# 16 KB a partition moved from DMA scratch and constants to one more place for weights

**Trace summary.** One profiled execution on the slowest core, in us unless ns is written; L12 is line 12 of the kernel. 1 busy time (PEld: TensorE's weight loads), 2 busy tenths in 40 slices (PEclk: granted clock), 3 DMA queues, 4 the chain that ended last, 5 costly groups with the idle time before them and its releaser, 6 DMA issues.

```text
span 1551.4 us, 21055 instructions
## 1 busy us (share of the span) xinstructions
PE 1264.4 (81%) x8433; PEld 738.4 (48%) x8433; DVE 740.9 (48%) x1771; ACT 469.2 (30%) x1251; POOL 273.2 (18%) x287
## 2 busy tenths in 40 slices
PE   7999999999999987989999887688755555555556
PEld 7787656665555546967755453255411111111112
DVE  5544212212211116347732686575667666667454
ACT  5832111111000106446632244242323232323223
POOL 0000000000000001001000233234433333433341
PEclk9999999999999999999999998889977777778687
DMA  9448999999999996453461399999999999999996
GB/s 370 163 172 358 427 423 426 425 425 426 424 427 424 425 410 262 167 214 109 163 257 54 143 400 421 422 371 412 420 421 421 421 421 422 421 421 420 422 421 275
DMA packets 64439, 544.10 MB, mean 351 GB/s; under 512 B 6608, under 2 KB 7120, under 8 KB 12368
## 3 DMA queue, kind: packets, MB, share of 16 engines
q1 hardware_dynamic: 26016, 273.84, 43.0%
q0 software_dynamic: 38016, 268.45, 42.0%
q10 hardware_dynamic: 304, 0.39, 0.1%
HBM read 541.61 MB, written 1.05 MB: 350 GB/s over the span
## 4 chain that ended last, share of the span: by engine, by line
DMA 47%; PE 37%; DVE 5%; ACT 5%; issue 4%; POOL 1%; another core or an unknown queue 0%; DVEq 0%; SPq 0%; POOLq 0%; ACTq 0%
PE PS L197 35%; DMA AR<-in_uv,CO 26%; DMA AR<-in_w_up 17%; DMA Wk<-in_w_up 3%; DVE AR L2316 2%; PE PS L207 2%; POOL AR L2539 1%; ACT HI L186 1%; DMA AR<-in_ck 1%; ACT Wk L2211 0%; DMA XN<-in_uv,CO 0%; ACT SM L2205 0%; DMA CO<-in_const 0%; ACT Wk L1830 0%; ACT RW L2201 0%
## 5 line engine op out<-in xcount | busy, mean ns | idle before, releaser
L197 PE MATMUL PS<-AR,Wk 64*64 64x512 f32 (+4 forms) x2288 | 427.9, 720 | 200.7 <-ACT Wk L2211 188.9
L2316 DVE CUSTOM_DVE_ANT_0 AR<-AR,PS 128x1024 f32<-128x1024 f32 x210 | 255.8, 1220 | 188.2 <-DMA AR<-in_uv,CO 177.5
L197 PEld LDWEIGHTS PS<-AR,Wk 64*64 64x64 f32 (+3 forms) x2288 | 120.6, 159 | 456.2 <-ACT Wk L2211 294.9
L2539 POOL DMA_INDIRECT AR<-in_uv,CO x202 | 192.7, 954 | 317.7 <-PE PS L197 273.1
L197 PE MATMUL PS<-AR 128*64 128x256 f32 (+3 forms) x1944 | 221.6, 390 | 19.4 <-DMA AR<-in_w_up 13.0
L197 PEld LDWEIGHTS PS<-AR 128*64 128x64 f32 (+2 forms) x1944 | 137.6, 139 | 109.6 <-issue 20.0
L308 POOL TENSOR_TENSOR ST<-ST 128x2 f32<-128x2 f32 (+3 forms) x14 | 12.8, 914 | 792.6 <-DVE ST L1114 477.3
L2201 ACT ACTIVATE RW<-SM 128x2 f32<-128x2 f32 (+1 forms) x132 | 27.0, 205 | 397.9 <-DVE SM L2316 375.9
L197 PE MATMUL PS<-Wk,AR 128*128 128x128 f32 (+2 forms) x976 | 118.9, 314 | 3.4 <-DMA Wk<-in_w_up 2.1
L197 PEld LDWEIGHTS PS<-Wk,AR 128*128 128x128 f32 (+1 forms) x976 | 103.1, 182 | 35.3 <-issue 17.7
L193 DVE TENSOR_TENSOR LO<-AR,HI 128x1024 fp32r<-128x1024 f32 x76 | 89.9, 1230 | 53.3 <-ACT HI L186 53.2
(11 more groups left out here) (298 smaller groups left out, 1621.4 us busy)
## 6 DMA issues: line engine op xcount, KB each, us to landing
AR<-in_w_gate SPq DMA_DIRECT2D x28, 2048.0 KB, 14.7
AR<-in_w_up SPq DMA_DIRECT2D x27, 2048.0 KB, 14.7
AR<-in_w_down SPq DMA_DIRECT2D x27, 2048.0 KB, 14.7
AR<-in_w_in SPq DMA_DIRECT2D x14, 2048.0 KB, 9.9
Wk<-in_w_up SPq DMA_DIRECT2D x5, 2048.0 KB, 14.7
Wk<-in_w_down SPq DMA_DIRECT2D x5, 2048.0 KB, 14.7
Wk<-in_w_gate SPq DMA_DIRECT2D x4, 2048.0 KB, 14.7
AR<-in_w_pq SPq DMA_DIRECT2D x4, 2048.0 KB, 11.9
```

Source lines behind the costliest of these rows:

```text
L197: return pe.matmul(o, l, r, start=start, stop=stop, skip_group_check=True)
L2316: t = dve.tensor_tensor_reduce(r, r, P(6 if g < 128 else 2, 2), 1.0, 0.0, ALU.mult, ALU.add, DT[:, g:g + 1])
L2539: pool.indirect_dma_start(RING[k], None, uv, bass.IndirectOffsetOnAxis(ap=IDX[:, g:g + 1], axis=0)).then_inc(g_in[k], 16)
```

**Old kernel.**

| | before |
|---|---|
| median of 3 runs | 1550.83 us |
| lowest, highest | 1550.03, 1552.78 us |
| span of the profiled execution | 1551.4 us |
| TensorE busy | 1264.4 us (81%) |
| VectorE busy | 740.9 us (48%) |
| GpSimd busy | 273.2 us (18%) |
| moved by the DMA engines | 544.10 MB, mean 351 GB/s |
| share of DMA in the chain that ended last | 47% |

**Task.**

```python
def hierarchical_moe(...):                    # first block, after the mixer
    for g in range(N_GROUPS):                 # 4 groups of 8 experts, two of them chosen for a token
        h = silu(einsum('nd,edf->nef', xt, w_gate[g])) * einsum('nd,edf->nef', xt, w_up[g])
        out = out + einsum('nef,efd->nd', h * combine[:, g, :, None], w_down[g])

def compress(t, w1, w2):                      # second block: keys and values in blocks of 32
    return gelu(tb @ w1, approximate=False) @ w2

def peer_ffn(u, w_q, sub_keys, u_tab, v_tab): # second block, the last layer
    q = (xt @ w_q).reshape(T, H, 2, PEER_DKEY // 2)
    s = einsum('thcd,hcnd->thcn', q, sub_keys)
    top_s, top_i = lax.top_k(s, K)            # 16 of 128 keys, twice; then 16 of the 256 sums
    ...
    act = gelu(einsum('cd,chkd->chk', xc, u_tab[ec]), approximate=False)
    return einsum('chk,chkd->cd', gc * act, v_tab[ec])
```

**Change tried.** The scratch that the program reserves for the descriptors of GpSimd's transfers is set to 2048 bytes a partition (it was not named before). The constants lose 512 columns (bd), which are loaded later over other constants, and the table of indices TIi keeps 4 rows of keys instead of 32. The space becomes EX8, place 9, of 128 x 4096. The experts go round eight places; the piece eg0 is issued in the first mixer without a wait. The first compression piece ck0 goes to place 9 and is issued ahead of b4. Of the query weights, pq2 goes to place 9 and is issued after the second mixer's last values, and pq3 takes place 0 at the step where pq2 was issued. Place 4 joins the gathers' ring at gather 46, which gives 16 half places at the end.

```diff
--- before.py
+++ after.py
@@ -13,8 +13,9 @@
 D = 1024
-NC_CONST = dict(ident=128, tri=128, neg=128, m01=128, negu=128, neg1=128, one=128, dist=384, cmpb=128, cmpv=16,
-                bd=512, esel=64, iota=128, sel=16, pst=16, plen=16)
+NC_CONST = dict(ident=128, tri=128, neg=128, negu=128, neg1=128, m01=128, one=128, dist=384, cmpb=128, cmpv=16,
+                esel=64, iota=128, sel=16, pst=16, plen=16)
+NC_LATE = dict(bd=512)
@@ -94,6 +95,7 @@
         RW = sb("RW", [128, 2048])
+        EX8 = sb("EX8", [128, 4096])
@@ -107,8 +109,10 @@
 
+        CO_WIDTH = sum(NC_CONST.values())
         ident = co["ident"]
+        co["bd"] = CO[:, 128:640]
@@ -139,8 +143,9 @@
         LO.append(rounded("LOW", "Wk", 5120, 4096))
-        loads, ring_uses = {}, [0] * 9
-        ring = [sem(f"ring{i}") for i in range(9)]
+        LO.append(None)
+        loads, ring_uses = {}, [0] * 10
+        ring = [sem(f"ring{i}") for i in range(10)]
@@ -148,18 +153,19 @@
                                          ("in2", w_in[2]), ("out0", w_out[0]), ("out1", w_out[1]))):
-            piece(name, src, (2, 3, 0, 1, 2, 0, 1)[n], (n + 1) % 2)
+            piece(name, src, (1, 0, 2, 3, 1, 2, 3)[n], (n + 1) % 2)
+        EXPERT_SLOTS = (9, 0, 1, 2, 3, 4, 5, 6)
         for ex in range(32):
-            piece(f"eg{ex}", rows8(w_gate[ex]), (3 * ex + 2) % 7)
-            piece(f"eu{ex}", rows8(w_up[ex]), (3 * ex + 3) % 7)
-            piece(f"ed{ex}", w_down[ex].rearrange("(h p c) n -> p h (c n)", h=2, c=2), (3 * ex + 4) % 7)
+            piece(f"eg{ex}", rows8(w_gate[ex]), EXPERT_SLOTS[3 * ex % 8])
+            piece(f"eu{ex}", rows8(w_up[ex]), EXPERT_SLOTS[(3 * ex + 1) % 8])
+            piece(f"ed{ex}", w_down[ex].rearrange("(h p c) n -> p h (c n)", h=2, c=2), EXPERT_SLOTS[(3 * ex + 2) % 8])
                 ("b0", w_in2[0], 0, 0), ("b1", w_in2[1], 1, 1), ("b2", w_in2[2], 2, 0), ("b3", w_in2[3], 3, 1), ("b4", w_in2[4], 0, 0),
-                ("b5", w_in2[5], 1, 1), ("b6", w_in2[6], 2, 0), ("b7", w_in2[7], 3, 1), ("ck0", ck1[0], 0, None), ("ck1", ck1[1], 1, None),
+                ("b5", w_in2[5], 1, 1), ("b6", w_in2[6], 2, 0), ("b7", w_in2[7], 3, 1), ("ck0", ck1[0], 9, None), ("ck1", ck1[1], 0, None),
                 ("cq", w_cq[0], 0, None), ("co", rows4(w_co), 4, None), ("o20", w_out2[0], 1, None), ("pq0", w_pq[0], 5, None),
-                ("pq1", w_pq[1], 3, None), ("pq2", w_pq[2], 0, None), ("pq3", w_pq[3], 4, None)):
+                ("pq1", w_pq[1], 3, None), ("pq2", w_pq[2], 9, None), ("pq3", w_pq[3], 0, None)):
@@ -168,7 +174,7 @@
             s = loads[name][1]
-            return AR[:, s * 4096:s * 4096 + 4096] if s < 6 else (Wk[:, 4800:8896], XN[:, :], Wk[:, 5120:9216])[s - 6]
+            return AR[:, s * 4096:s * 4096 + 4096] if s < 6 else (Wk[:, 4800:8896], XN[:, :], Wk[:, 5120:9216], EX8[:, :])[s - 6]
@@ -351,16 +357,17 @@
                 load_piece(sp, name)
-            sp.dma_start(CO[:, 128:], const[:, 128:]).then_inc(ld_co, 16)
+            sp.dma_start(CO[:, 128:], const[:, 128:CO_WIDTH]).then_inc(ld_co, 16)
             sp.dma_start(WR, w_r.rearrange("p (c n) -> p c n", c=8)).then_inc(ld_wr, 16)
+            load_piece(sp, "eg0", len(load_order))
 
-            for name, step in (("eu0", "k3"), ("out0", "g1"), ("out1", "u1"), ("eg0", "v1"), ("eu1", "turn2.1"), ("ed0", "r01"),
-                               ("ed1", "r01"), ("eg1", "r11"), ("eg2", "r11")):
+            for name, step in (("eu0", "k3"), ("out0", "g1"), ("out1", "u1"), ("ed0", "v1"), ("eu2", "turn2.1"), ("eg1", "r01"),
+                               ("ed1", "r01"), ("eu1", "r11"), ("eg2", "r11")):
@@ -663,7 +670,7 @@
                 for k, name in enumerate((f"eg{ex}", f"eu{ex}", f"ed{ex}")):
-                    j = 3 * ex + k - 7
+                    j = 3 * ex + k - 8
@@ -1237,7 +1244,7 @@
         junk = AR[:, 6 * 4096 + 1024:6 * 4096 + 3072].rearrange("p (t d) -> p t d", t=2)
-        ld_mem = sem("ld_mem")
+        ld_mem, ld_bd = sem("ld_mem"), sem("ld_bd")
@@ -1245,9 +1252,11 @@
             sp.dma_start(MM, mem.rearrange("(t p) d -> p t d", p=128)).then_inc(ld_mem, 16)
+            sp.dma_start(co["bd"], const[:, CO_WIDTH:]).then_inc(ld_bd, 16)
+            load_piece(sp, "ck0", len(load_order))
             for name, step in (("b4", b_pe.at("q3")), ("b5", b_pe.at("k3")),
-                               ("b6", b_pe.at("va1")), ("b7", b_pe.at("qb3")), ("ck0", b_pe.at("kv3")), ("ck1", b_pe.at("vb1")),
-                               ("b8", b_pe.at("cmp")), ("b9", b_pe.at("cmp")), ("wa", b_pe.at("g01")), ("wb", b_pe.at("g11")),
+                               ("b6", b_pe.at("va1")), ("b7", b_pe.at("qb3")), ("ck1", b_pe.at("kv3")), ("b9", b_pe.at("vb1")),
+                               ("b8", b_pe.at("cmp")), ("wa", b_pe.at("g01")), ("wb", b_pe.at("g11")),
@@ -1583,6 +1592,7 @@
                     dve.wait_ge(*b_pe.at("spread"))
+                    dve.wait_ge(ld_bd, 16)
@@ -1745,11 +1755,11 @@
         JUNKE = AR[:, at7 + 3072:at7 + 4096]
-        b0 = Bump(CO, 128, 2000)
+        b0 = Bump(CO, 128, 1488)
         TF = b0(512, "p (a k) -> p a k", a=32)
-        TIi = b0(512, "p (a k) -> p a k", a=32).bitcast(U32)
+        TIi = b0(64, "p (a k) -> p a k", a=4).bitcast(U32)
@@ -1873,6 +1883,7 @@
             sp.dma_start(GROW, gp).then_inc(ld_gp, 16)
+            load_piece(sp, "pq2", len(load_order))
@@ -2036,12 +2047,12 @@
         def two_of(slot):
-            v = AR[:, slot * 4096:slot * 4096 + 4096] if slot < 6 else XN[:, :]
+            v = AR[:, slot * 4096:slot * 4096 + 4096] if slot < 6 else {7: XN, 9: EX8}[slot][:, :]
 
-        GROWS = {0: (2, l_pe.at("a11")), 2: (1, l_pe.at("r01")), 4: (7, l_pe.at("r11")), 62: (5, k_pe.at("q01b")), 72: (3, k_pe.at("q11b")),
-                 82: (0, k_pe.at("q21b")), 92: (4, k_pe.at("q31b"))}
+        GROWS = {0: (2, l_pe.at("a11")), 2: (1, l_pe.at("r01")), 4: (7, l_pe.at("r11")), 46: (4, k_pe.at("w1b")), 62: (5, k_pe.at("q01b")),
+                 72: (3, k_pe.at("q11b")), 82: (9, k_pe.at("q21b")), 92: (0, k_pe.at("q31b"))}
@@ -2058,7 +2069,7 @@
             free.append(place_of[g])
-        g_in = [sem(f"g_in{k}") for k in range(15)]
+        g_in = [sem(f"g_in{k}") for k in range(17)]
@@ -2076,7 +2087,7 @@
         APART = range(248, 256)
-        g_second = [sem(f"g_second{k}") for k in range(15)]
+        g_second = [sem(f"g_second{k}") for k in range(17)]
@@ -2092,9 +2103,8 @@
         def peer_sp(sp):
-            for name, step in (("pq2", k_pe.at("cq1b")), ("pq3", k_pe.at("w1b"))):
-                sp.wait_ge(*step)
-                load_piece(sp, name)
+            sp.wait_ge(*k_pe.at("cq1b"))
+            load_piece(sp, "pq3")
@@ -2278,7 +2288,7 @@
 
-        def top16(dve, src, vals, idx, rws, between):
+        def top16(dve, src, vals, idx, rws, between, places=16):
@@ -2286,7 +2296,7 @@
                 for a in rws:
-                    t = dve.max_index(idx[:, a, k:k + 8], vals[:, a, k:k + 8], src[:, a, :])
+                    t = dve.max_index(idx[:, a % places, k:k + 8], vals[:, a, k:k + 8], src[:, a, :])
@@ -2371,7 +2381,7 @@
                 at += (s1 - s0) * nb
-            dve.tensor_copy(TF[:, a0:a0 + 2 * nh, :], TIi[:, a0:a0 + 2 * nh, :]).then_inc(*own.up())
+            dve.tensor_copy(TF[:, a0:a0 + 2 * nh, :], TIi[:, a0 % 4:a0 % 4 + 2 * nh, :]).then_inc(*own.up())
@@ -2420,7 +2430,7 @@
                 dve.wait_ge(*keys_at(n))
-                top16(dve, S, TS, TIi, [a0 + 2 * half, a0 + 2 * half + 1], dots if n > 1 else nothing)
+                top16(dve, S, TS, TIi, [a0 + 2 * half, a0 + 2 * half + 1], dots if n > 1 else nothing, 4)
@@ -2431,7 +2441,7 @@
             dve.wait_ge(*l_act.at("s00" + "ab"[h]))
-            top16(dve, S, TS, TIi, [2 * h, 2 * h + 1], nothing)
+            top16(dve, S, TS, TIi, [2 * h, 2 * h + 1], nothing, 4)
@@ -2623,7 +2633,7 @@
     d["iota"] = np.broadcast_to(b, (128, 128))
-    return np.concatenate([np.asarray(d[k], np.float32).reshape(128, -1) for k in NC_CONST], 1)
+    return np.concatenate([np.asarray(d[k], np.float32).reshape(128, -1) for k in (*NC_CONST, *NC_LATE)], 1)
@@ -2686,7 +2696,7 @@
 
-    nc = bacc.Bacc("TRN2", target_bir_lowering=False, num_devices=1)
+    nc = bacc.Bacc("TRN2", target_bir_lowering=False, num_devices=1, dynamic_dma_scratch_size=2048)
```

**Estimate beforehand.** The prediction took full transfers (425 and 417 GB/s) and a TensorE wait at the compression as the bounds. It took 4.9 + 4 + 5.0 = 13.9 us off 1550.83, so 1537 us, range 1532 to 1545.

**After the run.** Faster: a run takes 1.1% less time than it did.

| | before | after |
|---|---|---|
| median | 1551.8 us (4 runs, 1550.03 to 1553.35) | 1533.41 us (4 runs, 1530.4 to 1536.75) |
| ratio to before | | 0.989, 95% interval 0.9877 to 0.9903 |
| span of the profiled execution | 1551.4 us | 1532.0 us |
| TensorE busy | 1264.4 us | 1252.2 us |
| moved by the DMA engines | 544.10 MB | 544.10 MB |

The account below looks back on a forecast made before the run.

Parts of the forecast that it names:

- The experts: Full transfers, 150 to 530 us: one weight piece moved into idle time brings the last expert's weights 4.9 us earlier.
- The compression: Wait from 664.21 us for its second piece: 4.7 us idle on TensorE, of which 4 us were to go.
- The gathers: Full 540 us stretch at 417 GB/s: one query weight unit moves to idle 840 to 880 us, saving 5.0 us.
- The ring's two more places: In the gathers' stretch: two added places gain nothing, because the transfers are always busy there.
- Late constants: The late 256 KB of constants fall in an idle stretch of the transfers and cost nothing.
- The way to slower: Small scratch stops GpSimd ahead of some 250 gathers, 0.1 us each, giving back 25 us: 1562 us; slower 0.05.

**Why the prediction was right, and where it was short.**

The forecast was 1537 us with a range of 1532 to 1545; 1533.41 us was measured. The main cause of the outcome is the one named: three pieces of 2 MB are fetched earlier, when the transfers have room. Two of them leave stretches in which the transfers are full, and each takes 5.0 us out of its stretch; with the third there in time, TensorE no longer waits at the compression, which is 6.6 us in that part. By stage, in the profiled executions, the end of the experts came 4.4 us earlier, the stretch from there to the first gather became 7.1 us shorter, and the gathers to the end 7.9 us; together 19.4 us. Expected were 4.9, 4 and 5.0 us, together 13.9.

- *The experts: 4.9 us, because the transfers and not TensorE set their end.* Right. The last w_up landed at 571.2 us in place of 575.5. With seven places put back alone it landed at 575.8 us and TensorE went on right behind it; over eight kernels, five with eight places and three with seven, the difference is 5.0 us. The shift came about as said: TensorE paced itself to 317.6 us and no longer only to 261.8. But the piece did not go into the idle stretch named, 60 to 80 us, where the rate stayed at 106 GB/s (105 before); it passed from 20 to 60 us, where the rate rose from 282 to 329 GB/s.
- *The compression: 4 us, the idle time of TensorE at the second piece.* The mechanism was right, the term was sized too small, and this is the step that cost most. The forecast counted the 4.7 us in which TensorE stood still and left out what follows them. The kernel before, in stretches of 2 us (PE, PEld, DVE, ACT, POOL busy us, granted clock, DMA share, GB/s):

```profile
668.00:670.00 2.00, 0.58 (x24) 0.13 (x8) 0.00 (x0) 0.08 (x1) 0.00 (x0) 1.00 1.03 442
670.00:672.00 2.00, 0.00 (x0) 0.00 (x0) 0.00 (x0) 0.00 (x0) 0.00 (x0) 1.00 0.42 168
672.00:674.00 2.00, 0.69 (x19) 0.58 (x27) 0.00 (x0) 0.00 (x0) 0.00 (x0) 0.91 0.00 0
674.00:676.00 2.00, 2.00 (x48) 1.53 (x40) 0.00 (x0) 0.00 (x0) 0.00 (x0) 0.50 0.00 0
676.00:678.00 2.00, 2.00 (x23) 1.04 (x6) 1.01 (x5) 1.07 (x2) 0.00 (x0) 0.74 0.31 66
...
692.00:694.00 2.00, 2.00 (x6) 1.52 (x6) 1.97 (x5) 1.88 (x7) 0.00 (x0) 0.50 0.00 0
```

  TensorE idles from about 668.6 to 673.3 us; then its clock is granted at 0.50, which is 1.2 GHz, from 674 us on. In the kernel after, the same work finds the full clock, 2.4 GHz:

```profile
663.00:665.00 2.00, 2.00 (x60) 1.61 (x67) 1.18 (x4) 1.81 (x8) 0.00 (x0) 1.00 0.82 188
665.00:667.00 2.00, 2.00 (x80) 1.67 (x64) 0.00 (x0) 0.00 (x0) 0.00 (x0) 1.00 1.01 434
667.00:669.00 2.00, 2.00 (x19) 1.66 (x11) 1.66 (x7) 1.67 (x2) 0.00 (x0) 1.00 1.02 414
...
688.00:690.00 2.00, 2.00 (x11) 1.10 (x9) 1.79 (x7) 1.40 (x4) 0.00 (x0) 0.50 0.39 72
```

  In the 665 to 667 us stretch TensorE ends 80 matmuls in 2 us; before it ended 48 at half the clock. The part around the compression took 61.5 us before and 54.9 us after, 6.6 us less, of which 4.7 are the wait and 1.9 the slower work behind it. With the compression pieces put back alone the wait was there again (9.02 us in the chain), the clock 0.50 from 668 to 674 us, and the same part took 62.4 us; in the kernel before with the small scratch alone it took 62.1. So the wait costs 6.6 to 7.5 us. The fall of the clock at 692 us (the last line of the kernel before) is not shown to come from it: the kernel after has one too, at 688 us, without such a wait, and the kernel with the compression pieces put back has the full clock from 676 to 702 us behind the same wait. What causes that fall stays open. The Trainium skill, "TensorE: Matmul & The Clock Gate", Part 1, says that the slower clock is TensorE's default and that activity lifts it. By that rule a wait costs more than its length, and these rows agree.
- *The gathers: 5.0 us for the unit of query weights that leaves them.* Right in size for what it names, but not in the place where the unit went: it was issued at 782.7 us and not in the stretch from 840 to 880 us, which moved 1 GB/s until the first gather came. With pq2 put back among the gathers alone they took 671.8 us where three kernels with the early pq2 took 668.0, 665.3 and 667.0, mean 666.8: 5.0 us.
- *The ring's two more places bring nothing, since the transfers are always busy.* The premise was wrong. Between 140 and 180 us after the first gather the rate was 364 GB/s before and 376 after, in place of 421, and GpSimd waited there for places that TensorE's sums had not set free (22.4 us in seven waits before, 16.2 us in four after). The average over 540 us, 417 GB/s, did not show it. Whether the longer ring shortens this gap stays open: taken away alone it made the gathers 2.9 us longer, but with the late pq2 beside it 0.5 us, where kernels that gather alike differ by 2.7 us. Of the 7.9 us, 5.0 are the unit of query weights, 1.9 a loss early in the gathers that only the one profiled execution of the kernel before had, and 1.1 this gap, which cost 5.4 us before and 4.3 after.
- *Late constants cost nothing.* Right. They were issued at 589.4 us and no engine waited for them.
- *The way to slower, a scratch too small for the gathers' descriptors, 25 us.* It did not come. The kernel before with the small scratch alone took 1551.43 us, ratio 1.001 (0.9997 to 1.0023), at 421 GB/s in the long stretch. No run shows the 0.1 us a gather that it assumed.

The whole times with parts put back were 1534.8 us with seven places, 1537.7 with the compression late, 1535.8 with pq2 late and 1537.9 with the whole gathers' part undone, against 1533.4. They were taken in other sessions than the changed kernel. Below the kernel before of their own session they lie 15.3, 12.4, 14.3 and 11.6 us, where the changed kernel lies 18.4 us below its own: losses of 3.1, 6.0, 4.1 and 6.8 us. All point the same way, but the kernel before alone ranged over 9.5 us in one session, so only the stages carry the sizes.

**What to carry to other kernels.**

Where transfers are full over a long stretch, space in SBUF is worth the bytes that it lets go ahead of the stretch, over the rate, once: one 2 MB place was worth about 5 us, and not 5 us each time round the ring. Price a wait of TensorE with the clock that follows it, not by its length alone: 4.7 us of standing still cost 6.6 to 7.5 us here. Look also where a piece that was moved really passes: here two went elsewhere than into the idle stretches picked for them, and the gain came all the same. Before calling a stretch full by its mean rate, cut it into short pieces; a mean of 417 against 421 GB/s over 540 us hid a gap of 40 us at 364 GB/s, worth 5.4 us.

**What the runs showed of the hardware.**

The descriptor scratch of GpSimd's gathers could be cut to 2048 bytes a partition at no cost, with up to 14 gathers' places of 128 rows of 8 KB in the kernel before (ratio 1.001, 0.9997 to 1.0023). The changed kernel, with 16 places and the same scratch, gathered at the same 421 GB/s over the long rest. The Trainium skill, "SBUF — State Buffer", section "SBUF size: 192, 224, or 256?", counts 16 KiB a partition for this scratch; here seven eighths of that could serve as space for data.
